# Constant matmuls on TensorE at four waits for a norm and ahead of each attention step of the second block

## The chip, the cores and the metric

## The reference

Two blocks of two layers each run over 512 tokens of width 1024 in float32. What matters here is the norm ahead of each large product, and in the second block two of its three mixers:

```python
def rmsnorm(x, g):
    xf = x.astype(jnp.float32)
    y = xf * lax.rsqrt(jnp.mean(xf * xf, axis=-1, keepdims=True) + NORM_EPS)
    return (y * g.astype(jnp.float32)).astype(x.dtype)
...
    # first block, per layer
    u = rmsnorm(h, attn_norm[l]);  h = h + hybrid_mixer(u, ...)
    u = rmsnorm(h, mlp_norm[l]);   h = h + jnp.square(jax.nn.relu(u @ w_up[l])) @ w_down[l]
...
    # second block, per layer
    q, k, v = (split_heads(t, SB_HEADS) for t in jnp.split(sb_cols, 3, axis=-1))
    o_sb = merge_heads(stick_breaking_attention(q, k, v))
    o_mla = mla_mixer(mla_cols, mla_q_norm, mla_w_uq, mla_kv_norm, mla_w_ukv)
    o_rwkv = rwkv7_mixer(rwkv_cols, ...)
    mix = jnp.concatenate([o_sb, o_mla, o_rwkv], axis=-1) @ w_o
    x = layer_norm(DEEPNORM_ALPHA * x + mix, ln1_g, ln1_b)
    u_act, u_gate = jnp.split(x @ ffn_w_up, 2, axis=-1)
...
def block(qb, start):   # of stick_breaking_attention
    z = jnp.einsum('bhqd,bhkd->bhqk', qb, k).astype(jnp.float32) * scale
    past = kpos[None, :] < qpos[:, None]
    log_keep = jnp.where(past, jax.nn.log_sigmoid(-z), 0.0)
    log_later = lax.cumsum(log_keep, axis=3, reverse=True) - log_keep
    w = jnp.where(past, jnp.exp(jax.nn.log_sigmoid(z) + log_later), 0.0)
    return jnp.einsum('bhqk,bhkd->bhqd', w.astype(v.dtype), v)
```

The MLA mixer is a causal softmax attention of four heads over the same tokens.

## The kernel before, in words

Activations lie transposed, with 8 chunks of 128 channels on the partitions and the 512 tokens along the free axis. A dense product splits weights and activations into a high and a low half and adds three matmuls (`product3`, lines 373 to 375). The eight PSUM banks are filled in turn; a planner (`Banks`) only counts fills, so that a matmul waits for `read[b]` until the last content of its bank has been taken away.

**Norms.** ScalarE squares the chunks, TensorE sums them over channels by a product with a matrix of ones (`norm_sum`, L315; `ln_pe`, L2035), VectorE and ScalarE make the inverse root, then the chunks are scaled and split into `u_hi` and `u_lo`, one by one. The dense product behind it waits for `u_lo`: chunk by chunk in the first block's attention and MLP, for all eight at once in the second block's MLP. The merge block ends with the sum of the MLP's norm, and a barrier of all engines (`close_block`, L177) stands between it and the MLP block; VectorE's reciprocal (L327) is its last work ahead of that barrier.

**The second block's attention** (L1430 to L1672) is a loop over 24 steps, written out, whose order is the program's (`steps2`). It carries 16 units of MLA (head and query tile), one started in each step from step 3 on, and 4 heads of stick-breaking, started at steps 0, 5, 10 and 15. TensorE's work in a step, in this order: scores `z` of a stick-breaking head (L1443); in steps 0 to 3 the queries, keys and values of MLA (L1450 to L1458); the sums over later keys of the head started three steps ago (L1468, called "later" below), which wait for GpSimd's mask (`sb_masked`); the output of the head started five steps ago (L1478), which waits for ScalarE's exponential (`sb_weight`); the scores of an MLA unit (L1490); the transposes of the unit of three steps ago (L1498); the output of the unit of four steps ago (L1509). ScalarE makes for each `z` a chain of Abs, Exp and Ln (L1529 to L1531) and takes MLA's outputs away (L1553), and VectorE makes their low halves (L1665), which frees the bank. In the trace `o2_hi` and `o2_lo` are called `u_hi` and `u_lo`, since they lie in the same place.

Of the kernel before, what the change touches and what calls it, by code (L numbers as in the profile page):

```python
# [16 lines left out]
L = 512  # L17
# [109 lines left out]
def build(nc, d, debug=False, stop=None):  # L127
    ctx = ExitStack()
    with ctx:
# [151 lines left out]
        def bank_to_fill(pe, jobs, name, it=None):  # L281

            b, n, per = jobs.at[name]
            if per:
                pe.wait_ge(read[b], it * per + (n - 1))
            elif n > 1:
                pe.wait_ge(read[b], n - 1)
            return b
# [21 lines left out]
        def norm_sum(pe, jobs, name, sq):  # L310

            b = bank_to_fill(pe, jobs, name)
            for c in range(DC):
                pe.wait_ge(S["squared"], c + 1)
                m = nc.tensor.matmul(ps[:, b, :], ones, sq[:, c % 4, :], start=(c == 0), stop=(c == DC - 1))  # L315
                m.then_inc(full[b] if c == DC - 1 else S["sq_used"], 1)

        def norm_root(act, jobs, name, r):
            act.wait_ge(*read_of(jobs, name))
            nc.scalar.activation(r, r, ACT.Sqrt).then_inc(S["root"], 1)  # L320
# [70 lines left out]
        with nc.Fori(0, DEPTH) as layer:  # L391
# [29 lines left out]
            with nc.Block() as block:  # L421
# [9 lines left out]
                @block.tensor  # L431
                def _(pe, jobs=jobs):
                    norm_sum(pe, jobs, "sum", four)

                    def tile(t):
                        if t % 2 == 0:
                            pe.wait_ge(S["w_lo"], t // 2 + 1)
                        dense_tile(pe, jobs, ("t", t), WA, t // 2, t % 2, S["u_lo"] if t == 0 else None)

                    tile(0)  # L440
                    tile(1)

                    b = bank_to_fill(pe, jobs, "ik_sum")
                    pe.wait_ge(S["ik_squared"], 1)
                    nc.tensor.matmul(ps[:, b, :], blk, iksq, start=True, stop=True).then_inc(full[b], 1)
                    for t in range(2, N_QK):
                        tile(t)

                    for s in range(N_V1):  # L450
                        k = S1_V + s
                        pe.wait_ge(S["w_lo"], k + 1)
                        w_hi, w_lo = (w[:, k % 2, :].rearrange("p (k c) -> p k c", c=256) for w in WA[1:])
                        for tb in range(TB):
                            b = bank_to_fill(pe, jobs, ("v", s, tb))
                            tok = slice(tb, L, TB) if s in (1, 2) else slice(tb * P, (tb + 1) * P)
                            for c in range(DC):
                                m = product3(ps[:, b, 0:256], u_hi[:, c, tok], u_lo[:, c, tok], w_hi[:, c, :], w_lo[:, c, :],
                                             c == 0, c == DC - 1)
                            m.then_inc(full[b], 1)  # L460
# [381 lines left out]
            jobs.plan_body([(w, q, j) for q in range(2) for w in ("gate", "branch") for j in range(3)], DC // 2)  # L842
            for n in range(DC):
                jobs.plan(("wo", n))
            jobs.plan("sum")
            N_C = N_MERGE + N_WO

            def merge_last(j):
# [3 lines left out]
            with nc.Block() as block:  # L852
# [16 lines left out]
                @block.tensor  # L869
                def _(pe, jobs=jobs):  # L870
                    for b in range(8):
                        pe.sem_inc(full[b], 1)
                        pe.sem_inc(read[b], 1)
                    with pe.Fori(0, DC // 2) as it:
                        for q in range(2):
                            for j in range(3):
                                if j != 1:
                                    pe.wait_ge(S["w_lo"], it * 4 + (2 * q + (j == 2) + 1))
                                w_hi, w_lo = (w[:, int(j == 2), (j % 2) * 1024:(j % 2) * 1024 + 1024]
                                              .rearrange("p (k c) -> p k c", c=P) for w in WC[1:])  # L880
                                b = bank_to_fill(pe, jobs, ("gate", q, j), it)
                                for c in range(DC):
                                    m = product3(ps[:, b, :], w_hi[:, c, :], w_lo[:, c, :], u_hi[:, c, :], u_lo[:, c, :],
                                                 c == 0, c == DC - 1)
                                m.then_inc(full[b], 1)
                            w_hi, w_lo = (w[:, 1, 1024:MERGE_B].rearrange("p (k c) -> p k c", c=P) for w in WC[1:])
                            for j in range(3):
                                t0, n = BR[j]
                                b = bank_to_fill(pe, jobs, ("branch", q, j), it)
                                for c in range(n):  # L890
                                    m = product3(ps[:, b, :], w_hi[:, t0 + c, :], w_lo[:, t0 + c, :], o_hi[:, t0 + c, :],
                                                 o_lo[:, t0 + c, :], c == 0, c == n - 1)
                                m.then_inc(full[b], 1)
                    for n in range(DC):
                        if n % 2 == 0:
                            pe.wait_ge(S["w_lo"], N_MERGE + n // 2 + 1)
                        dense_tile(pe, jobs, ("wo", n), WC, n // 2, n % 2, S["m_lo"] if n == 0 else None, x=(m_hi, m_lo), first=1)
                    norm_sum(pe, jobs, "sum", four)

                @block.scalar  # L900
                def _(act, jobs=jobs):
# [79 lines left out]
            with nc.Block() as block:  # L981
# [12 lines left out]
                @block.tensor  # L994
                def _(pe, jobs=jobs):
                    for b in range(8):
                        pe.sem_inc(full[b], 1)
                        pe.sem_inc(read[b], 1)
                    pe.sem_inc(S["slab_used"], 1)
                    with pe.Fori(0, 2) as hf:  # L1000
                        for t in range(HF):
                            if t % 2 == 0:
                                pe.wait_ge(S["w_lo"], hf * NS + (t // 2 + 1))
                            dense_tile(pe, jobs, ("up", t), WF, t // 2, t % 2, S["u_lo"] if t == 0 else None, it=hf)
                        for k in range(HF // 2):
                            pe.wait_ge(S["w_lo"], hf * NS + (HF // 2 + k + 1))
                            w_hi, w_lo = (w[:, k % 2, :].rearrange("p (k c) -> p k c", c=D) for w in WF[1:])
                            for c in range(2):
                                t = 2 * k + c
                                pe.wait_ge(S["hidden_kept"], hf * HF + (t + 1))  # L1010
                                for n in range(DC):
                                    b = jobs.at["down", n][0]
                                    if t == 0:
                                        bank_to_fill(pe, jobs, ("down", n), hf)
                                    f = slice(n * P, (n + 1) * P)
                                    m = product3(ps[:, b, :], w_hi[:, c, f], w_lo[:, c, f], hid_hi[:, t, :], hid_lo[:, t, :],
                                                 t == 0, t == HF - 1)
                                    if t == HF - 1:
                                        m.then_inc(full[b], 1)
                            if k < HF // 2 - 1:  # L1020
                                m.then_inc(S["slab_used"], 1)
# [140 lines left out]
        with nc.Fori(0, DEPTH) as layer:  # L1162
# [247 lines left out]
                    yield m, s  # L1410

            jobs = Banks()
            for k0, (m, s) in enumerate(steps2()):
                if s[0] is not None:
                    for c in range(TB):
                        jobs.plan(("z", s[0], c))
                if k0 < MLA_HEADS:
                    for name in ("qs", "q", "k"):
                        jobs.plan((name, k0))
                    jobs.plan(("mv", k0))  # L1420
                if s[2] is not None:
                    for c in range(TB):
                        jobs.plan(("later", s[2], c))
                if s[4] is not None:
                    jobs.plan(("sb", s[4]))
                if m[0] is not None:
                    jobs.plan(("logits", m[0]))
                if m[2] is not None:
                    jobs.plan(("pt", m[2]))
                if m[3] is not None:  # L1430
                    jobs.plan(("o", m[3]))

            with nc.Block() as block:
                @block.tensor
                def _(pe, jobs=jobs):
                    uq = mla_w[:, 0:1536].rearrange("p (k c) -> p k c", k=2)
                    ukv = mla_w[:, 1536:2048]
                    for k0, (m, s) in enumerate(steps2()):
                        if s[0] is not None:
                            hd = s[0]  # L1440
                            for c in range(TB):
# [638 lines left out]
            with nc.Block() as block:  # L2080
# [17 lines left out]
                def _(pe, jobs=jobs):  # L2098
# [6 lines left out]
                        dense_tile(pe, jobs, ("wo", n), W2, n // 2, n % 2, x=(o2_hi, o2_lo))  # L2105
                    ln_pe(pe, "mean1", 0)
                    ln_pe(pe, "var1", 1)
                    pe.wait_ge(S["u_lo"], DC)
                    with pe.Fori(0, ROUNDS) as it:
                        for j in range(4):  # L2110
# [319 lines left out]
```

## Time and profile before

| | us |
|---|---|
| median of 3 runs (4043.13 to 4050.5) | 4047.05 |
| the profiled execution: its time | 4055.29 |
| its span, first to last instruction | 4053.2 |
| TensorE matmul busy | 3664.8 (90% of the span) |
| TensorE weight load busy | 2877.5 (71%) |
| VectorE busy | 1706.2 (42%) |
| ScalarE busy | 1465.6 (36%) |
| GpSimd busy | 780.4 (19%) |
| mean granted TensorE clock | 0.946 |

A matmul is counted from its issue to its modelled end, and successive ones overlap in the pipeline, so a busy TensorE says where it had work, not how fast it went. A float32 product of 128x512 appears as two MATMUL records. Idle time in brackets, with the engine and the line that ended it, tells what TensorE waited for.

### The profile page before, as it was taken

Reading aid. Unit: us, or ns where it says so; the run is one execution under the profiler, and the core shown is the slowest. Engines: PE = TensorE matmul, PEld = TensorE weight load, DVE = VectorE, ACT = ScalarE, POOL = GpSimd, SP = SyncE. Lnnn points to the kernel's source line nnn. Section 1 sums busy time; section 2 is a strip of 40 time slices with the busy share of each in tenths; the row PEclk is TensorE's granted clock in tenths of the full one; section 3 lists DMA queues with packets and bytes.
Section 4 is the critical chain, followed back from the end, with each engine's and each line's share of the span. In section 5 each row is a group of like instructions: output and inputs, shape, how many; then the busy total and the mean of one; then the engine's idle time right before and its main releaser. Section 6 shows DMA issues by size and latency. Waiting matters only on the chain. (4 is left out here: it accounts for less than half of the span.)

```text
span 4053.2 us, 55186 instructions
## 1 busy us (share of the span) xinstructions
PE 3664.8 (90%) x22392; PEld 2877.5 (71%) x22392; DVE 1706.2 (42%) x2653; ACT 1465.6 (36%) x2242; POOL 780.4 (19%) x445
## 2 busy tenths in 40 slices
PE   6999998999799989989997978679997988969997
PEld 4886686888589658868885748558885746847885
DVE  5539433413263873341312635444422534453433
ACT  4636432323263562232313342233413343223422
POOL 1005200444300340024433320011102321001100
PEclk9999999999899899999998979889998978989999
DMA  3200131222221002222223100112221200012221
GB/s 130 96 1 23 47 108 66 93 98 99 73 94 42 1 23 100 98 73 94 93 72 111 52 0 3 43 55 101 93 94 69 73 0 2 24 62 73 94 103 52
DMA packets 38658, 266.69 MB, mean 66 GB/s; under 512 B 4784, under 2 KB 5040, under 8 KB 7472
## 3 DMA queue, kind: packets, MB, share of 16 engines
q1 hardware_dynamic: 38448, 263.74, 18.5%
q8 instruction: 150, 2.46, 0.3%
q14 instruction: 60, 0.49, 0.0%
HBM read 261.63 MB, written 2.10 MB: 65 GB/s over the span
## 5 line engine op out<-in xcount | busy, mean ns | idle before, releaser
L1067 POOL TENSOR_TENSOR w_lo_f<-raw_f,w_hi_f 128x2048 fp32r<-128x2048 f32 x64 | 296.0, 4625 | 908.5 <-ACT w_hi_f L361 908.5
L373 PE MATMUL ps<-u_hi,w_hi_d 128*128 128x512 f32 x832 | 327.7, 394 | 93.1 <-DVE w_lo_d L367 54.0
L374 PE MATMUL ps<-u_lo,w_hi_d 128*128 128x512 f32 x832 | 326.8, 393 | 0.0
L375 PE MATMUL ps<-u_hi,w_lo_d 128*128 128x512 f32 x832 | 326.4, 392 | 0.0
L730 POOL TENSOR_SCALAR sc<-sc,small 128x768 f32<-128x768 f32 (+4 forms) x144 | 176.5, 1227 | 628.3 <-DVE small L831 627.6
L367 DVE TENSOR_TENSOR w_lo_d<-raw_d,w_hi_d 128x2048 fp32r<-128x2048 f32 x74 | 169.5, 2293 | 283.0 <-ACT w_hi_d L361 283.0
L373 PEld LDWEIGHTS ps<-u_hi,w_hi_d 128*128 128x128 f32 x832 | 158.3, 190 | 129.4 <-DVE w_lo_d L367 55.6
L373 PE MATMUL ps<-u_hi,w_hi_f 128*128 128x512 f32 x512 | 203.2, 397 | 32.5 <-DVE u_lo L351 32.5
L361 ACT ACTIVATE w_hi_d<-raw_d 128x2048 fp32r<-128x2048 f32 x74 | 140.9, 1907 | 247.2 <-PE ps L375 241.3
L361 ACT ACTIVATE w_hi_f<-raw_f 128x2048 fp32r<-128x2048 f32 x64 | 122.5, 1913 | 264.3 <-PE ps L375 249.6
L375 PE MATMUL ps<-u_hi,w_lo_f 128*128 128x512 f32 x512 | 204.2, 399 | 0.0
L374 PE MATMUL ps<-u_lo,w_hi_f 128*128 128x512 f32 x512 | 203.8, 398 | 0.0
L375 PE MATMUL ps<-hid_hi,w_lo_f 128*128 128x512 f32 x512 | 202.4, 395 | 0.0
L374 PE MATMUL ps<-hid_lo,w_hi_f 128*128 128x512 f32 x512 | 201.6, 394 | 0.0
L373 PE MATMUL ps<-u_hi,w_hi_a 128*128 128x512 f32 x432 | 172.4, 399 | 31.0 <-POOL u_lo L351 27.8
L373 PE MATMUL ps<-hid_hi,w_hi_f 128*128 128x512 f32 x512 | 200.1, 391 | 0.0
L373 PE MATMUL ps<-u_hi,w_hi_p 128*128 128x512 f32 x352 | 145.9, 414 | 49.7 <-DVE w_lo_p L1348 46.1
L374 PEld LDWEIGHTS ps<-u_lo,w_hi_d 128*128 128x128 f32 x832 | 158.2, 190 | 33.1
L375 PEld LDWEIGHTS ps<-u_hi,w_lo_d 128*128 128x128 f32 x832 | 158.1, 190 | 33.1
L1078 DVE TENSOR_TENSOR hid<-hid 128x512 f32<-128x512 f32 x64 | 115.5, 1804 | 151.0 <-ACT hid L1054 150.7
L374 PE MATMUL ps<-u_lo,w_hi_a 128*128 128x512 f32 x432 | 169.3, 392 | 0.0
L375 PE MATMUL ps<-u_hi,w_lo_a 128*128 128x512 f32 x432 | 169.3, 392 | 0.0
(373 smaller groups left out, 8512.1 us busy)
## 6 DMA issues: line engine op xcount, KB each, us to landing
raw_d<-in_w SPq DMA_DIRECT2D x74, 1024.0 KB, 4.8
raw_f<-in_w SPq DMA_DIRECT2D x64, 1024.0 KB, 4.8
raw_c<-in_w SPq DMA_DIRECT2D x40, 1088.0 KB, 5.0
raw_a<-in_w SPq DMA_DIRECT2D x36, 1024.0 KB, 4.9
raw_p<-in_w SPq DMA_DIRECT2D x24, 1024.0 KB, 4.9
cst<-in_cst SPq DMA_DIRECT2D x1, 2112.0 KB, 8.1
h<-in_x SPq DMA_DIRECT2D x8, 256.0 KB, 4.7
mla_w<-in_w SPq DMA_DIRECT2D x2, 1024.0 KB, 6.8
```

Source lines behind the costliest of these rows:

```text
L361: nc.scalar.activation(hi[:, k % 2, 0:width], raw[:, k % raw.shape[1], 0:width], ACT.Copy).then_inc(S["w_hi"], 1)
L367: nc.vector.tensor_tensor(lo[:, k % 2, 0:width], raw[:, k % raw.shape[1], 0:width], hi[:, k % 2, 0:width].bitcast(F32), ALU.subtract).then ...
L373: nc.tensor.matmul(out, w_hi, x_hi, start=start, stop=False)
L374: nc.tensor.matmul(out, w_hi, x_lo, start=False, stop=False)
L375: return nc.tensor.matmul(out, w_lo, x_hi, start=False, stop=stop)
L730: nc.gpsimd.tensor_scalar(sc[:, k % 4, 0:w], sc[:, k % 4, 0:w], small[:, 8 + k % 4:9 + k % 4], None, ALU.mult).then_inc(S["scaled"], 1)
L1067: nc.gpsimd.tensor_tensor(WF[2][:, k % 2, :], WF[0][:, k % 2, :], WF[1][:, k % 2, :].bitcast(F32), ALU.subtract).then_inc(S["w_lo"], 1)
L1078: nc.vector.tensor_tensor(x, x, x, ALU.mult).then_inc(S["relu_kept"], 1)
```

## The change

A helper multiplies the matrix of ones by the first 512 columns of the constants, so many times, into a bank that the next real product overwrites. It is called at five places, each once in each of two layers: ten times behind the sum of the attention's norm (first block), six behind the sum of the MLP's norm at the end of the merge block, seven at the head of the MLP block, two at the head of each of the steps 1 to 23 of the second block's attention, and seventeen behind the second sum of the layer norm (second block). No other engine's instructions change.

```diff
+        def keep_busy(b, count):
+
+
+            for _ in range(count):
+                nc.tensor.matmul(ps[:, b, :], ones, cst[:, 0:L], start=True, stop=True)
+
...
                     norm_sum(pe, jobs, "sum", four)
+                    keep_busy(jobs.at["t", 0][0], 10)
...
-            jobs.plan("sum")
+            for name in ("sum", "idle"):
+                jobs.plan(name)
...
                     norm_sum(pe, jobs, "sum", four)
+                    keep_busy(bank_to_fill(pe, jobs, "idle"), 6)
...
                     pe.sem_inc(S["slab_used"], 1)
+                    keep_busy(jobs.at["up", 0][0], 7)
...
             jobs = Banks()
+            first_bank = []
             for k0, (m, s) in enumerate(steps2()):
+                first_bank.append((jobs.next, jobs.fills[jobs.next]))
...
                     for k0, (m, s) in enumerate(steps2()):
+                        if k0 > 0:
+                            b, n = first_bank[k0]
+                            if n > 0:
+                                pe.wait_ge(read[b], n)
+                            keep_busy(b, 2)
...
                     ln_pe(pe, "var1", 1)
+                    b, n, _ = jobs.at["conv", 0]
+                    pe.wait_ge(read[b], n - 1)
+                    keep_busy(b, 17)
                     pe.wait_ge(S["u_lo"], DC)
```

In the changed kernel the line of the helper's matmul is L322, and the lines behind it move by 6 to 17. TensorE's order in steps 3 to 7 of the attention, before (L1468 later, L1490 MLA scores, L1443 `z`, L1478 output, L1498 transposes):

```order
L1468 MATMUL ps<-sp_7362,cst 128x128 x2
L1490 MATMUL ps<-mk,mq 128x128 x2
L1443 MATMUL ps<-sbqk 128x512
...
L1443 MATMUL ps<-sbqk 128x128
L1478 MATMUL ps<-zs_7360,sbv 64x512
...
L1478 MATMUL ps<-zs_7360,sbv 64x128
L1490 MATMUL ps<-mk,mq 128x128 x2
L1498 MATMUL ps<-cst,sc_7350 128x128
```

The same piece of the changed kernel, where L1485 is the old L1468, L1507 the old L1490, L1460 the old L1443, L1495 the old L1478, L1515 the old L1498:

```order
L1507 MATMUL ps<-mk,mq 128x128
L322 MATMUL ps<-cst 128x512 x2
L1507 MATMUL ps<-mk,mq 128x128
L322 MATMUL ps<-cst 128x512 x2
L1460 MATMUL ps<-sbqk 128x512
...
L1460 MATMUL ps<-sbqk 128x128
L1495 MATMUL ps<-zs_7384,sbv 64x512
...
L1495 MATMUL ps<-zs_7384,sbv 64x128
L1507 MATMUL ps<-mk,mq 128x128
L322 MATMUL ps<-cst 128x512 x2
L1507 MATMUL ps<-mk,mq 128x128
L1515 MATMUL ps<-cst,sc_7374 128x128
```

Two constant products now stand ahead of the scores of step 4, of `z` in step 5 and of the scores of step 6; those of step 5 stand ahead of `z`, not between `z` and the output that waits for ScalarE.

TensorE's order at the turn from step 8 to steps 9 and 10, before, with the semaphores that each row waits for:

```order
L1490 MATMUL ps<-mk,mq 128x256 [waits bank1_read]
L1498 MATMUL ps<-cst,sc_7350 128x128 [waits bank2_read,scaled]
L1509 MATMUL ps<-pt_7351,mv 64x128 [waits bank3_read]
L1490 MATMUL ps<-mk,mq 128x256 [waits bank4_read]
L1498 MATMUL ps<-cst,sc_7350 128x128 [waits bank5_read,scaled]
L1509 MATMUL ps<-pt_7351,mv 64x128 [waits bank6_read,bank2_read]
L1443 MATMUL ps<-sbqk 128x512 [waits bank7_read]
```

And in the changed kernel:

```order
L1507 MATMUL ps<-mk,mq 128x256 [waits bank1_read]
L1515 MATMUL ps<-cst,sc_7374 128x128 [waits bank2_read,scaled]
L1526 MATMUL ps<-pt_7375,mv 64x128 [waits bank3_read]
L322 MATMUL ps<-cst 128x512 [waits bank4_read]
L322 MATMUL ps<-cst 128x512
L1507 MATMUL ps<-mk,mq 128x256 [waits bank4_read]
L1515 MATMUL ps<-cst,sc_7374 128x128 [waits bank5_read,scaled]
L1526 MATMUL ps<-pt_7375,mv 64x128 [waits bank6_read,bank2_read]
L322 MATMUL ps<-cst 128x512 [waits bank7_read]
L322 MATMUL ps<-cst 128x512
L1460 MATMUL ps<-sbqk 128x512 [waits bank7_read]
```

The constant products of step 9 now take the wait for bank 4 that the scores had, and the scores stand behind both.

At the turn from the merge block to the MLP block the order was (L315 the norm's sum, L373 the first product of the MLP):

```order
L315 MATMUL ps<-four,cst 128x512 x8
L852 UNCONDITIONAL_BRANCH
L994 UNCONDITIONAL_BRANCH
L1000 UNCONDITIONAL_BRANCH
L1000 ISA
L285 ISA
L373 MATMUL ps<-u_hi,w_hi_f 128x512
```

It is now:

```order
L315 MATMUL ps<-four,cst 128x512 x8
L322 MATMUL ps<-cst 128x512 x6
L860 UNCONDITIONAL_BRANCH
L1003 UNCONDITIONAL_BRANCH
L322 MATMUL ps<-cst 128x512 x7
L1010 UNCONDITIONAL_BRANCH
L1010 ISA
L285 ISA
L379 MATMUL ps<-u_hi,w_hi_f 128x512
```

Six constant products stand ahead of the barrier and seven behind it.

## Rows read from the trace of the kernel before

**Rows 1.** The page: busy time of each engine over the span.
```profile
PE 3664.8 (90%) x22392; PEld 2877.5 (71%) x22392; DVE 1706.2 (42%) x2653; ACT 1465.6 (36%) x2242; POOL 780.4 (19%) x445
```

**Rows 2.** Timeline (start us, us, what, idle before), attention norm, layer 0, PE.
```profile
38.21 0.77 PE L373 MATMUL ps<-u_hi,w_hi_a 128*128 128x512 f32 x1 [11.59 <-POOL u_lo L351]
...
41.50 0.58 PE L373 MATMUL ps<-u_hi,w_hi_a 128*128 128x512 f32 x1
...
49.03 0.50 PE L373 MATMUL ps<-u_hi,w_hi_a 128*128 128x512 f32 x1 [0.26 <-POOL u_lo L351]
```

**Rows 3.** Timeline, MLP norm of the first block, layer 0, PE and DVE.
```profile
685.57 6.60 PE L315 MATMUL ps<-four,cst 128*128 128x512 f32 x15
...
693.59 3.35 DVE L327 RECIPROCAL rstd<-rstd 128x512 f32<-128x512 f32 x1 [0.70 <-ACT rstd L320]
...
708.12 0.76 PE L373 MATMUL ps<-u_hi,w_hi_f 128*128 128x512 f32 x1 [15.95 <-DVE u_lo L351]
...
715.61 0.50 PE L373 MATMUL ps<-u_hi,w_hi_f 128*128 128x512 f32 x1 [0.31 <-DVE u_lo L351]
```

**Rows 4.** Timeline, layer norm of the second block, layer 0, PE.
```profile
2704.14 0.79 PE L373 MATMUL ps<-u_hi,w_hi_d 128*128 128x512 f32 x1 [19.58 <-POOL u_lo L2187]
...
2707.62 0.39 PE L375 MATMUL ps<-u_hi,w_lo_d 128*128 128x512 f32 x1
```

**Rows 5.** Stretches of the attention block (length, busy by engine, clock, DMA).
```profile
2311.40:2344.70 33.30, 31.94 (x88) 12.62 (x88) 15.12 (x30) 15.35 (x22) 5.85 (x13) 1.00 0.00 1
2352.60:2362.80 10.20, 6.50 (x13) 3.68 (x14) 4.81 (x8) 1.27 (x6) 5.35 (x6) 0.50 0.00 0
2369.70:2376.50 6.80, 6.09 (x13) 2.76 (x12) 3.90 (x7) 2.46 (x6) 1.83 (x4) 0.51 0.00 0
2379.90:2393.50 13.60, 11.36 (x26) 6.05 (x27) 4.05 (x11) 7.17 (x17) 3.62 (x6) 0.50 0.00 0
2400.40:2410.60 10.20, 10.20 (x22) 4.93 (x21) 2.81 (x8) 6.32 (x9) 2.51 (x5) 0.50 0.00 0
2420.90:2424.30 3.40, 3.40 (x7) 1.76 (x6) 0.00 (x0) 0.00 (x0) 1.08 (x1) 0.51 0.00 0
2434.50:2437.90 3.40, 3.25 (x5) 1.18 (x6) 0.58 (x2) 1.12 (x4) 0.34 (x1) 0.51 0.00 0
2311.40:2442.60 131.20, 105.80 (x344) 54.55 (x344) 50.18 (x123) 59.12 (x105) 35.41 (x52) 0.82 0.00 1
```

**Rows 6.** Timeline, attention block, layer 0: PE at its waits, and ACT's chain.
```profile
2336.05 4.50 PE L1468 MATMUL ps<-sp,cst 128*128 128x512 f32 x20
...
2344.75 2.37 PE L1478 MATMUL ps<-zs,sbv 128*64 128x512 f32 x8 [1.40 <-ACT zs L1543]
...
2352.62 0.69 PE L1509 MATMUL ps<-pt,mv 128*64 128x128 f32 x2 [3.60 <-ACT pt L1562]
...
2356.99 7.44 PE L1468 MATMUL ps<-sp,cst 128*128 128x512 f32 x20 [3.68 <-POOL sp L1582]
...
2367.34 0.70 PE L1490 MATMUL ps<-mk,mq 96*128 96x256 f32 x2 [2.01 <-DVE u_lo L1665]
...
2376.35 1.27 ACT L1529 ACTIVATE sp<-zs 128x1280 f32<-128x1280 f32 x1 [3.33 <-DVE zs L1608]
...
2382.13 0.66 PE L1509 MATMUL ps<-pt,mv 128*64 128x128 f32 x2 [4.40 <-DVE u_lo L1665]
...
2389.11 6.75 PE L1468 MATMUL ps<-sp,cst 128*128 128x512 f32 x20
...
2399.26 0.91 PE L1490 MATMUL ps<-mk,mq 96*128 96x384 f32 x2 [1.96 <-DVE u_lo L1665]
...
2420.49 1.82 PE L1468 MATMUL ps<-sp,cst 128*128 128x512 f32 x2 [1.14 <-POOL sp L1582]
...
2430.49 0.63 PE L1498 MATMUL ps<-cst,sc 128*128 128x128 f32 x4 [1.60 <-DVE u_lo L1665]
...
2434.65 3.72 PE L1478 MATMUL ps<-zs,sbv 128*64 128x512 f32 x6 [2.52 <-ACT zs L1543]
```

## The prediction

> **What bounds the kernel now.** I read the page's busy shares first: TensorE holds matmuls for 90% of the span and no other engine more than 42% [rows 1], so what is put on TensorE costs unless it falls into one of its waits, and what quickens TensorE pays unless a wait follows. Then the stretches with their granted clock, and last the timeline at the places that the change touches, for two questions: how long TensorE waits there and for whom, and at which of its two levels the clock stands when work resumes.
>
> **The price of one constant product.** It has the shape of the norm's sum, a float32 product of 128x512 in two records. Fifteen such records take 6.60 us, of which the last holds some 0.6 [rows 3]: (6.60 - 0.6) / 14 = 0.43 us a record, 0.86 a product at 2.4 GHz, twice that at 1.2. So ten cost 8.6, seven 6.0, six 5.1, seventeen 14.6, and the pair ahead of a step 1.72. Added in the program: 2 x (10 + 6 + 7 + 17 + 46) = 172 products, 148 us of TensorE at the high clock.
>
> **Attention norm, first block.** TensorE waits 11.59 us and resumes at 1.2 GHz; a product is short again from 41.50 on [rows 2]. Ten products fit into the wait. What a fast clock gives back is nothing: the tile takes its chunks of u_lo one by one, and at 49.03, long after the clock had risen, TensorE still waits for one. GpSimd sets the end of this tile. I take 0 for both layers; between 0 and -0.3.
>
> **MLP norm, first block.** The wait is 15.95 us, from 692.17 to 708.12 [rows 3], with a barrier in it. Again the products start slow, and again it costs nothing: at 715.61, after the slow stretch, TensorE waits 0.31 us for VectorE's u_lo, so it had not fallen behind. The gain is 0. The six products ahead of the barrier end at 692.17 + 5.1 = 697.3, while VectorE's reciprocal, the last work there, ended at 693.59 + 3.35 = 696.94. The barrier comes 0.4 us later, in two layers +0.8; between 0 and +1.4 (a product of slack at 2 x 0.7). The seven behind it take 6.0, or about 9 if the clock has fallen meanwhile, out of the 10 us or so that are left; u_lo is again what is waited for. I take 0.
>
> **Layer norm, second block.** TensorE waits 19.58 us for all of u_lo and then runs at 1.2 GHz from 2704.14 to 2707.6 [rows 4]. Nothing paces it here, so a fast clock would save half of these 3.5 us, 1.75. The seventeen products take 14.6 and leave 5.0 us idle, in which the clock may fall as before: gains that end in a wait of several us are not safe. 0 to -3.5 for two layers; I take -1.7.
>
> **The second block's attention.** It holds 92 of the 172 products, and the sum is decided here. The block of layer 0 lasts 131.2 us, of which TensorE is busy 105.8, so it waits 25.4. In six stretches it ran at 1.2 GHz, busy for 6.50 + 6.09 + 11.36 + 10.20 + 3.40 + 3.25 = 40.8 us [rows 5]; half of that, 20.4, is the most that the clock can return. The 23 pairs add 39.6. If every wait were filled and the clock never fell, the block would be 39.6 - 25.4 - 20.4 = -6.2 us shorter: that is the floor, and the question is how far the true order stays from it.
>
> Step by step, in layer 0 [rows 5, 6]:
>
> - Steps 1 to 5. From the block's start to 2344.70 TensorE is busy but for 1.36 us, and that is the wait of step 5's output, behind `z`. The clock is at 1.00. Five pairs stand ahead of the `z` of step 5 and nothing hides them; ScalarE's chain of Abs, Exp and Ln, on which the next steps hang, starts when VectorE has taken that `z` away. +8.6.
> - Steps 6 to 10. The waits of 3.60 (for ScalarE) and 3.68 (for GpSimd's mask) take the pairs of steps 6 to 8, 5.2 us. The "later" sums behind them took 7.44 us for the same 20 records that took 4.50 at the high clock: -2.9 if the filled waits keep it up. The pairs of steps 9 and 10 come before `z`, but before the `z` of step 10 is used VectorE has other work and ScalarE starts its chain only at 2376.35, and TensorE waits 4.40 us at 2382.13 for what stands behind that chain. I take these pairs as hidden. -2.9, running sum +5.7.
> - Steps 11 to 15. After 2382.13 TensorE runs without a wait to the end of "later" at 2395.9, so the pairs of 11 to 13, 5.2 us, are bare. The 7 us up to 2389.11 are at 1.2 GHz. At the high clock they would shrink by about a third (half less what doesn't scale), 2.4, and the balance be +2.8; with the wait of 4.40 still in front, the pairs may run slow themselves, 10. I take +5. "Later" goes from 6.75 to 4.5, -2.2. The wait of 1.96 at 2399.26 is for a bank; the pair there waits for the same bank, and so does not fill it but stands behind it; it and the pair of step 15 put the next `z` back by 3.4, of which a faster `z` returns about 2.2. +1.2. Running sum +9.7.
> - Steps 16 to 18. Three pairs, 5.2, against waits of about 2 us, 1.14 of it at 2420.49: +3. "Later" faster: -1.3. Running sum +11.4.
> - Steps 19 to 23. The waits of 1.60 and 2.52 nearly take two pairs (+0.9), the output of the last head runs 1.2 faster, the pairs of 21 and 22 are bare (+3.4), and that of step 23 has no work behind it and delays the barrier by some 1.0. +4.1.
>
> That makes +15.5 us in a layer, of 39.6 added. With every uncertain stretch at the high clock it is about +12; with no gain from the clock and the bare pairs of steps 11 to 22 partly at 1.2 GHz about +33. For two layers +31, between +24 and +66, with -12 as the floor that the order excludes.
>
> The page "TensorE: Matmul & The Clock Gate" of the Trainium skill (Part 1, The HAM clock gate) says that activity releases the throttle, and so that constant work would be enough to hold the high clock; the clock of 1.00 in the first 33.3 us of the block, with TensorE busy nearly throughout, agrees [rows 5]. By that rule alone the block would come near the floor, since it counts the clock and not the order. It is the second rival below.
>
> **Sum.** 0 + 0.8 - 1.7 + 31 = +30 us. The profiled execution took 4055.3 us, 2.1 more than its span, and would take 4085. It lies 8.2 above the median of the runs, 4047.05, which is the number to compare with: 4047 + 30 = 4077 us, 0.7% slower.
>
> **The rivals.**
> 1. *The pairs are all but bare and often slow* (for it: the clock stands at 0.50 for 13.6 us around a wait of 4.40 that the change leaves in place, and each pair there would cost 3.4; against it: the pairs are denser work than what they stand among). 2 x 33 = +66, 4113 us.
> 2. *The clock pays* (the other side). The mechanism is the clock in the attention block: 40.8 slow us a layer, 20.4 to win. It decides if more of the waits absorb pairs than I allow: with 20.4 won in full and 24 of the 25.4 us of waits filled, the layer loses nothing but gains 4.8 or so, and the layer norms give their 3.5: 4047 - 10 - 3.5 + 0.8 = 4034 us. The point from which it is faster is 39.6 us covered by both together. Against it stands steps 1 to 5: 8.6 us of pairs where the clock is already high and no wait is.
> 3. *A wash.* Every uncertain stretch runs at the high clock, so a layer is at +12 (above), and of its first 8.6 us and of the 3.4 us of the pairs of 21 and 22 most is caught up, since VectorE and ScalarE are busy for less than half of the block [rows 5] and may stand in nobody's way: a layer at +3, in all +5, 4052 us.
>
> **How the numbers follow.** The forecast 0.66, rival 1 0.12, rival 2 0.10, rival 3 0.12. What a measurement of this kernel tells from no change is about 0.2%, 8 us. Slower takes the forecast and rival 1, and a little of rival 3: 0.80. The same 0.10, faster 0.10. The range is 4052 to 4106 us: the wash is its lower end, and its upper end takes in most of the way to rival 1; some 0.2 is left outside.
>
> **What would show it.** In the profile of the changed kernel, L322 should have 344 records of some 0.43 us pace, the attention block of layer 0 should be about 147 us long, `z` of step 5 should start 8.6 us later from the block's start, the MLP's first product should come at most 0.5 later from the norm's sum, and the first product behind the layer norm should come at the same distance, at either clock. The prediction is wrong if the block is shorter than 137 us or longer than 160, or if the clock is at 1.00 throughout and the gain from it is seen at the end of the block.

## The result and the profile after

The changed kernel takes 4081.56 us (median of 4 runs, 4079.49 to 4087.82), the kernel before 4046.68 in the same series: a ratio of 1.0089, with an interval of 1.0071 to 1.0106, or 35 us more. Forecast were 4077 us and +30. Ratios and intervals, here and below, are those on record for the undisturbed executions of both kernels (the series of the experiments hold one of 4344.53 us and one of 11060.9 us that are left out), and they are not the quotients of the medians beside them. The profiled executions lie only 24.8 us apart (4078.0 and 4053.2 of span): that of before was long for its kernel, as the prediction noted, of which more below.

The first line of the page, to be read beside [rows 1]:

```profile
PE 3780.3 (93%) x22736; PEld 2923.7 (72%) x22736; DVE 1706.6 (42%) x2653; ACT 1466.6 (36%) x2242; POOL 780.4 (19%) x445
```

TensorE has 344 records more, 115.5 us more of busy time, and the other engines are where they were. The 172 products would take 148 us at the high clock; the other 32 us came back from shorter records of other work.

Stretches of the changed kernel in the block of layer 0 (length; busy of PE, PEld, DVE, ACT and POOL; clock; DMA), to be read beside [rows 5]:

```profile
2312.50:2346.00 33.50, 33.46 (x83) 12.47 (x84) 11.44 (x17) 13.58 (x18) 3.78 (x8) 1.00 0.00 1
2380.00:2400.00 20.00, 16.77 (x50) 8.40 (x49) 6.67 (x19) 10.68 (x19) 4.55 (x7) 0.83 0.00 1
2312.50:2461.80 149.30, 134.47 (x436) 66.16 (x436) 50.69 (x124) 59.74 (x105) 35.52 (x52) 0.94 0.00 0
```

The clock of the block rose from 0.82 to 0.94, and the block still went from 131.2 to some 149 us: TensorE's idle time fell from 25.4 to 14.8, not to nothing. Of the 39.6 us that the 23 pairs take at the high clock, the waits took 10.6; busy time rose by 28.7, so faster records of the other work gave back some 11 (an estimate, 39.6 less 28.7).

TensorE at its waits in that block (L322 the constant products, L1460 `z`, L1526 MLA's output, L1485 the sums over later keys, L1495 the output of a stick-breaking head), to be read beside [rows 6]:

```profile
2312.54 0.67 PE L1460 MATMUL ps<-sbqk 64*128 64x512 f32 x1 [1.57 <-PEq L177]
...
2350.69 2.42 PE L1460 MATMUL ps<-sbqk 64*128 64x512 f32 x8
2353.04 2.37 PE L1495 MATMUL ps<-zs,sbv 128*64 128x512 f32 x8
...
2361.35 0.43 PE L1526 MATMUL ps<-pt,mv 128*64 128x128 f32 x2 [1.21 <-ACT pt L1579]
2361.71 1.98 PE L322 MATMUL ps<-cst 128*128 128x512 f32 x4
2365.72 4.60 PE L1485 MATMUL ps<-sp,cst 128*128 128x512 f32 x20 [2.02 <-POOL sp L1599]
...
2373.24 2.85 PE L322 MATMUL ps<-cst 128*128 128x512 f32 x4 [2.01 <-DVE u_lo L1682]
...
2388.41 0.66 PE L1526 MATMUL ps<-pt,mv 128*64 128x128 f32 x2 [3.23 <-DVE u_lo L1682]
2389.00 3.78 PE L322 MATMUL ps<-cst 128*128 128x512 f32 x4
...
2400.30 4.50 PE L1485 MATMUL ps<-sp,cst 128*128 128x512 f32 x20
...
2408.20 3.68 PE L322 MATMUL ps<-cst 128*128 128x512 f32 x4 [1.95 <-DVE u_lo L1682]
...
2424.23 0.84 PE L1526 MATMUL ps<-pt,mv 128*64 128x128 f32 x6 [2.85 <-DVE u_lo L1682]
2425.00 3.42 PE L322 MATMUL ps<-cst 128*128 128x512 f32 x4
...
2463.86 3.70 PE L1862 MATMUL ps<-w4t,cst 128*128 128x512 f32 x8 [1.96 <-DVE w4t L1947]
```

Three things are to be seen. `z` of step 5 follows the pairs without a wait, 38.15 us after the first `z`. The pairs at 2373.24 and 2408.20 wait for VectorE themselves, as those scores did before: they stand behind the wait, not in it. And three pairs took 3.4 to 3.8 us to the modelled end of their last record, where most took 1.98 (2389.00, 2408.20, 2425.00), and a fourth 2.85 (2373.24), each behind a wait that they could not fill.

At the norms of the changed kernel (attention norm, MLP norm, layer norm), beside [rows 2 to 4]:

```profile
38.80 0.47 PE L379 MATMUL ps<-u_hi,w_hi_a 128*128 128x512 f32 x1 [3.01 <-POOL u_lo L357]
...
49.63 0.50 PE L379 MATMUL ps<-u_hi,w_hi_a 128*128 128x512 f32 x1 [0.27 <-POOL u_lo L357]
...
697.32 5.31 PE L322 MATMUL ps<-cst 128*128 128x512 f32 x12
706.35 9.01 PE L322 MATMUL ps<-cst 128*128 128x512 f32 x14 [3.72 <-issue]
714.79 0.79 PE L379 MATMUL ps<-u_hi,w_hi_f 128*128 128x512 f32 x1
...
719.84 0.50 PE L379 MATMUL ps<-u_hi,w_hi_f 128*128 128x512 f32 x1 [0.30 <-DVE u_lo L357]
...
2720.33 0.79 PE L379 MATMUL ps<-u_hi,w_hi_d 128*128 128x512 f32 x1 [5.05 <-POOL u_lo L2207]
2720.92 0.63 PE L380 MATMUL ps<-u_lo,w_hi_d 128*128 128x512 f32 x1
```

In the attention norm the first dense product now runs at the high clock, 0.47 in place of 0.77, and TensorE only waits more often for u_lo. In the MLP norm the seven products took 9.0 us, having started slow, and no longer fitted: the dense product at 714.79 starts 17.31 us after the norm's sum, without a wait, where it was 15.95 before. The 24th dense record nevertheless starts 24.97 after the sum (24.80 before), as in layer 1, where the first came at 16.12: u_lo paces them. Behind the layer norm 5.05 us were left idle, and the dense products start slow again, with records of 0.79 and 0.63.

### The profile page after: what moved, and what is told of

The parts are those of the page before. It is cut to its first block and busy times, and to the rows that moved or that the text cites. A ratio compares the mean times of both kernels' runs of the same rounds, so it can differ in the third digit from the quotient of the medians.

```text
span 4078.0 us, 55874 instructions
## 1 busy us (share of the span) xinstructions
PE 3780.3 (93%) x22736; PEld 2923.7 (72%) x22736; DVE 1706.6 (42%) x2653; ACT 1466.6 (36%) x2242; POOL 780.4 (19%) x445
## 5 line engine op out<-in xcount | busy, mean ns | idle before, releaser
L373 DVE TENSOR_TENSOR w_lo_d<-raw_d,w_hi_d 128x2048 fp32r<-128x2048 f32 x74 | 169.5, 2292 | 283.0 <-ACT w_hi_d L367 283.0
L322 PE MATMUL ps<-cst 128*128 128x512 f32 x344 | 175.9, 652 | 18.4 <-DVE u_lo L1682 10.9
L1088 DVE TENSOR_TENSOR hid<-hid 128x512 f32<-128x512 f32 x64 | 115.5, 1805 | 151.0 <-ACT hid L1064 150.7
```

The lines of the kernel that those rows point to most:

```text
L322: nc.tensor.matmul(ps[:, b, :], ones, cst[:, 0:L], start=True, stop=True)
L373: nc.vector.tensor_tensor(lo[:, k % 2, 0:width], raw[:, k % raw.shape[1], 0:width], hi[:, k % 2, 0:width].bitcast(F32), ALU.subtract).then ...
L1088: nc.vector.tensor_tensor(x, x, x, ALU.mult).then_inc(S["relu_kept"], 1)
```

## The experiments

Each experiment is an edit of the changed kernel. In all but "the norms alone" the products at the norms are taken out as shown for the attention alone (the two with 22 products keep the call behind the layer norm), and the diffs below leave that part out. Times are medians beside the kernel before on the same chip. The traces tell more than the times here: code ahead of the attention that these kernels have in common moved by up to 10 us between profiled executions (the block of layer 0 began between 2308.2 and 2318.2 us in the kernels without products at the norms ahead of it), while in layer 0 a block's inner distances repeat to 0.2 us. So milestones are given in us after the block's first `z`, in layer 0. "Later" 1, 2 and 3 are the sums of steps 8, 13 and 18, w4t is the first product behind the block.

| kernel | z, step 5 | later 1 | z, step 10 | later 2 | z, step 15 | later 3 | w4t | ratio of the time |
|---|---|---|---|---|---|---|---|---|
| before | 29.55 | 45.62 | 57.08 | 77.74 | 90.17 | 109.12 | 133.80 | |
| the change | 38.15 | 53.18 | 67.07 | 87.76 | 102.74 | 123.79 | 151.32 | 1.0089 |
| attention only | 38.15 | 53.18 | 67.07 | 87.74 | 102.72 | 123.77 | 151.31 | 1.0107 |
| norms only | 29.55 | 45.63 | 57.03 | 77.72 | 90.16 | 109.10 | 133.74 | 0.9993 |
| steps 6 to 23 | 29.56 | 46.85 | 62.39 | 81.70 | 94.99 | 116.03 | 143.56 | 1.0059 |
| steps 1 to 5 | 38.14 | 53.17 | 64.40 | 85.06 | 97.50 | 116.36 | 140.97 | 1.0023 |
| steps 11 to 13 | 29.56 | 45.63 | 57.04 | 81.76 | 91.42 | 109.68 | 132.72 | |
| four in place of two | 51.58 | 68.30 | 83.88 | 109.33 | 127.75 | 155.03 | 191.15 | 1.0272 |
| 16 in the waits | 29.55 | 45.62 | 54.24 | 73.90 | 85.17 | 104.59 | 126.00 | 0.9960 |

**The attention alone**, with all products at the norms taken out:

```diff
-                    keep_busy(jobs.at["t", 0][0], 10)
-            for name in ("sum", "idle"):
-                jobs.plan(name)
+            jobs.plan("sum")
-                    keep_busy(bank_to_fill(pe, jobs, "idle"), 6)
-                    keep_busy(jobs.at["up", 0][0], 7)
-                    b, n, _ = jobs.at["conv", 0]
-                    pe.wait_ge(read[b], n - 1)
-                    keep_busy(b, 17)
```

> Only the 23 pairs of the second block's attention, none of the constant products at the norms. Theory of the order (the pairs cost where TensorE has no wait ahead of what others need): +31 us over the kernel before, the whole change but 1; the block of layer 0 about 17 us longer. Rival (the norms carry part of the loss, by the barrier and by products that run slow there): clearly less than the whole change, +20 or under.

Measured: 4081.94 us against 4046.30, a ratio of 1.0107 (1.0080 to 1.0135), +36 us by the medians and +43 (32 to 55) by the ratio, which one execution of 4116.76 draws up, and a block 17.5 us longer. The whole loss is here; the rival falls.

**The norms alone:**

```diff
-                        if k0 > 0:
+                        if False:
```

> Only the products at the norms (10, 6, 7 and 17), none in the attention steps. Theory of the pacing (u_lo sets the end of the first tile at the first block's norms, the layer norm may give up to 1.75 a layer): -1 us, between -4 and +2. Rival (the clock pays wherever a slow stretch is seen: half of 3.3, 6.1 and 3.5 us in each of two layers): -13 us.

Measured: 4041.32, a ratio of 0.9993 (0.9984 to 1.0002), no change that can be told. The trace is finer. From the end of the norm's sum to the 24th dense record it is 23.0 us at the attention norm (23.0 before), 24.97 at the MLP norm (24.80) and 26.57 and 26.55 at the layer norm (26.49 and 26.48). None of the four places gives anything back in this trace, and the MLP norm costs 0.17. At the layer norm that distance varies by itself: in traces without any products there it lies between 26.30 and 27.78. The rival's 13 us fall.

**Steps 6 to 23 alone:**

```diff
-                        if k0 > 0:
+                        if k0 > 5:
```

> Pairs only in steps 6 to 23 of the attention, none at the norms. Theory of the order: these are 36 of the 46 pairs, but half hidden and partly paid back by the clock: +14 us. Rival (every pair costs alike): 18/23 of 31, +24 us.

Measured: 4072.09, a ratio of 1.0059 (1.0046 to 1.0072), +24 us. The blocks of the trace grew by 9.8 us in layer 0 and 7.5 in layer 1, together 17, and the rest of this profile's +23.0 in span lies in code that did not change. Layer 1 is better set beside the same layer of the kernel with the norms alone, whose slow start was as long (13.7 us): 148.63 against 139.30, +9.3. By the block, the pairs of steps 6 to 23 cost more than the 7 that the theory of the order gave, and less than the 13.7 that 18 of 23 equal parts of 17.5 would be. The time is the rival's (+19 to +29 by the interval), the trace lies between the two.

**Steps 1 to 5 alone:**

```diff
-                        if k0 > 0:
+                        if 0 < k0 <= 5:
```

> Pairs only in steps 1 to 5 of the attention, none at the norms. Theory of the order: all bare, 5 x 1.72 in each of two layers, +17 us. Rival (every pair costs alike): 5/23 of 31, +7 us.

Measured: 4056.36, a ratio of 1.0023 (1.0014 to 1.0032), +9 us. `z` of step 5 is 8.59 us late, as forecast for bare pairs, and the block ends 7.2 us late: the five pairs are bare and 1.4 us is caught up behind them, at the `z` of step 10. Five of 23 equal parts would be 3.8. So a pair's place decides what it costs: 1.4 us each in steps 1 to 5 by the block, 0.5 each in steps 6 to 23 (9.8 by 18). The time, though, came out at little more than half of the +17, which lies outside its interval (+6 to +13), and nearer to the rival's +7. The two blocks of the trace give +12 (7.2 and 4.8); with layer 1 set beside that of the norms alone, whose slow start was as long, it is 6.7 there (146.00 against 139.30), and +14.

**Two pairs' worth in place of one**, attention alone:

```diff
-                            keep_busy(b, 2)
+                            keep_busy(b, 4)
```

> Attention only, four products ahead of each step 1 to 23 in place of two, none at the norms. Theory of the order (with two, the waits that can be filled and the clock's return are used up, but for some 9 us a layer): the second pairs add 39.6 - 6 = 33 us to the block of layer 0, to about 184 us, +100 us in all. Rival (a pair costs 0.76 us as measured with two, the rest is covered): 168 us, +70 in all.

Measured: 4160.96, a ratio of 1.0272 (1.0251 to 1.0294), +110 us (the median of before in this series was high, 4054.25; the interval is 102 to 119). The second two products of each step added 191.15 - 151.32 = 39.8 us to the block, as much as the 39.6 that they take at the high clock. The rival falls, and my own 33 was too kind.

```profile
2314.50:2502.00 187.50, 175.94 (x525) 84.19 (x526) 50.37 (x124) 60.50 (x105) 35.43 (x52) 0.93 0.00 1
```

That stretch of the kernel with four (same columns as above) shows 11.6 us idle, against 14.8 with two, at a clock of 0.93 against 0.94. So the waits took 3 us more, and products that ran slow took it back: three of the fours took 5.40 to 6.06 us, where most took 3.60 or 3.70. What products at the head of a step can win is all but used up by the first two.

**Steps 11 to 13 alone:**

```diff
-                        if k0 > 0:
+                        if 11 <= k0 <= 13:
```

> Pairs only ahead of steps 11, 12 and 13 of the attention, none at the norms. Theory of the order (bare pairs, with a clock that they raise a little earlier): the sums of step 13 start 2.8 to 7 us later than 77.7 after the first z, and take 4.5 in place of 6.75. Rival (dense products between the transposes bring the clock up at once and pay for themselves): no later than 78.5.

Measured: the sums of step 13 start at 81.76, 4.02 us late, and take 4.50. That is inside the 2.8 to 7, for bare pairs, and the rival's 78.5 is missed. But the block ends at 132.72, 1.1 us earlier than before. "Later" took 4.50 in place of 6.75, `z` of step 15 2.42 in place of 4.63 and the output behind it 2.34 in place of 4.53, though the wait behind that grew from 1.07 to 3.76. So these three pairs, none of them in a wait, in sum paid for themselves, if barely; the rival's idea holds at the end of the block, where its number does not. These are two layers of one profiled execution (132.72 in both); the kernel has no more than that one time, 4046.83, which tells nothing.

**Behind the layer norm, 22 products in place of 17**, and nothing elsewhere, nor in the attention:

```diff
-                    keep_busy(b, 17)
+                    keep_busy(b, 22)
```

> Only behind the layer norm's second sum in the second block, and 22 products in place of 17 (18.9 of the 19.6 us of the wait, 0.7 left). Theory (with 17 the clock fell in the 5.0 us that were left, and nothing was won): the first dense products now run at 2.4 GHz, the 24th of them starts 1.7 us earlier after the norm's sum than before (26.5 us), -3.5 us in all. Rival (the clock there doesn't depend on the products, or they come to lie in front of the dense product): the same 26.5 or more, 0 to +1 us.

Measured: 4050.10 against 4054.25, a ratio of 0.9996 (0.9983 to 1.0009), not to be told from nothing. The trace shows more:

```profile
2683.87 19.05 PE L322 MATMUL ps<-cst 128*128 128x512 f32 x44
2703.66 0.49 PE L379 MATMUL ps<-u_hi,w_hi_d 128*128 128x512 f32 x1 [0.74 <-POOL u_lo L2203]
2703.99 0.40 PE L380 MATMUL ps<-u_lo,w_hi_d 128*128 128x512 f32 x1
```

The wait is filled but for 0.74 us, the records behind it are at 0.4, and the 24th dense record starts 24.95 and 24.96 us after the sum in the two layers, against 26.49 and 26.48: 1.5 us a layer, and below all of the 26.30 to 27.78 of the traces without products there. The theory holds, at a size that a time of 4050 us doesn't show.

**Products in the waits of the attention**, 16 a layer in place of 46, none at the norms:

```diff
-                        if k0 > 0:
-                            b, n = first_bank[k0]
+                        def idle_fill(k, count):
+                            b, n = first_bank[k]
                             if n > 0:
                                 pe.wait_ge(read[b], n)
-                            keep_busy(b, 2)
+                            keep_busy(b, count)
+                        if k0 in (8, 20):
+                            idle_fill(k0, 3 if k0 == 8 else 2)
...
+                        if k0 in (7, 10, 15):
+                            idle_fill(k0 + 1, {7: 3, 10: 5, 15: 3}[k0])
                         if m[3] is not None:
                             k = m[3]
```

> Attention only, and constant products only in waits of TensorE: three ahead of the output of step 7, three at the head of step 8, five between transposes and output of step 10, three there in step 15, two at the head of step 20; 16 a layer in place of 46, none at the norms. Theory of the order (what hurt was the place of the pairs, what helped was the clock): nothing is delayed, the slow stretches shrink, the block of layer 0 goes from 133.8 to about 127 us, -12 us in all. Rival (the chain of ScalarE, VectorE and GpSimd sets the pace of the steps, and a faster TensorE only waits longer): the block within 1.5 us of 133.8, -2 us in all. Second rival (five products are not enough to keep the clock up among transposes): the stretches around 2382 slow as before, same figures as the first rival.

Measured: 4036.07 against 4054.25, a ratio of 0.9960 (0.9939 to 0.9981), faster than the kernel before by 0.4%, 16 us (8 to 25), with 12 expected. The block of layer 0 ends at 126.00, 7.8 us earlier, with 127 expected. Both rivals fall. Timeline at the waits of steps 7, 8 and 10, and the stretches of the block and of step 10:

```profile
2347.38 2.74 PE L322 MATMUL ps<-cst 128*128 128x512 f32 x6
2350.41 2.84 PE L322 MATMUL ps<-cst 128*128 128x512 f32 x6
2353.87 4.60 PE L1483 MATMUL ps<-sp,cst 128*128 128x512 f32 x20 [0.61 <-POOL sp L1599]
...
2371.22 4.46 PE L322 MATMUL ps<-cst 128*128 128x512 f32 x10
2376.16 0.41 PE L1526 MATMUL ps<-pt,mv 128*64 128x128 f32 x2 [0.48 <-DVE u_lo L1682]
```

```profile
2308.30:2431.60 123.30, 110.13 (x376) 55.60 (x376) 50.16 (x123) 58.98 (x104) 35.41 (x52) 0.92 0.00 1
2371.00:2383.00 12.00, 9.42 (x33) 4.51 (x32) 4.55 (x14) 9.93 (x19) 4.23 (x7) 1.00 0.00 1
```

The waits of 3.60, 3.68 and 4.40 us [rows 6] are filled without making anything late, "later" 1 takes 4.60 in place of 7.44 us, and around step 11 the clock is at 1.00 where it was at 0.50. In the stretch of 123.3 us TensorE is busy for 110.13, of which the 16 products are 13.8 at the high clock; what is left, 96.4, is 9.4 less than the 105.8 before (an estimate), and 7.8 of it is seen at the block's end. The clock is worth that much here. The kernel differs from the change in two things, the place of the products and their number, 16 for 46; that the place alone makes the difference isn't shown by it.

**Both of the last two together.**

> The 16 products in the waits of the attention and the 22 behind the layer norm's sum together. Theory: the sum of both, -15 us. Rival (neither pays, or only one): -2 to -5 us.

Measured: 4039.53, a ratio of 0.9965 (0.9951 to 0.9979), a gain, with the interval at -8 to -20 us. By the ratio it is -14 us, with -15 expected. It is no better than the 16 alone, though the distance at the layer norm was again 24.98 and 24.99; the 3 us that it should add are within the noise.

**Four products more, behind the first `z` of the block**, beside the 16 in the waits:

```diff
+                        if k0 == 0:
+                            keep_busy(jobs.at["qs", 0][0], 4)
```

> The 16 products in the waits of the attention, and four more behind the first z of step 0, none at the norms. In most profiles the layer that starts its attention at 1.2 GHz stays there for some 17 us with TensorE busy throughout, and its first sums over later keys start 31 to 33 us after the first z in place of 24.7. 
Measured: 4037.24 against 4052.42, a ratio of 0.9960 (0.9946 to 0.9974), as with the 16 alone. In layer 0, which started fast, the sums of step 3 came at 28.14, the 3.46 us of the four. In layer 1, which started slow, they came at 31.48, against 29.53 to 32.82 in slow starts with no constant product ahead of these sums. So nothing was won by that time. The "29 or less" was missed and the rival's 34 as well. In this trace the slow stretch lasted 6.8 us, against 10.2 to 17.0 in the eleven slow starts of the other profiles, but its length varies by itself, and one trace does not settle it.

## Why the prediction was right

The total, +30 against +35, the side and the place were right. Point by point:

- *The price of a product* held: twenty records behind the attention norm took 8.58 us, 0.43 each, so that a pair takes 1.72 us at the high clock; it took 3.4 to 3.8 where the clock was low. L322 has 344 records.
- *The attention norm and the MLP norm*: the sizes held. Nothing is gained, since u_lo paces the first tile; 0 was forecast, 0.0 and +0.17 a layer were measured. The barrier cost 0.17 a layer at most in place of 0.4. One sign was missed: the MLP's first product was to come at most 0.5 later and came 1.36 later in layer 0 (0.17 in layer 1). I gave the seven products 10 us or so behind the barrier; they started only 8.87 us after the sum, at 706.35, so that 7.2 were left until u_lo, and they took 9.0. It cost nothing for the same reason, u_lo.
- *The layer norm*: I took -1.7 out of 0 to -3.5. It was 0 or worse: the 24th dense record came at 27.55 and 26.54 in the changed kernel, against 26.49 and 26.48, which is within what this distance varies by. With 5.0 us left idle the records behind started slow (0.79); with 0.74 left, and 22 products, they did not (0.49), so the products left out were the reason.
- *Steps 1 to 5*: +8.6 forecast, +8.60 measured at `z`. Alone, 1.4 of it is caught up by the block's end, which also decides against rival 3, for which most of it had to be.
- *Steps 6 to 10*: running sum +5.7 at the output that waits behind ScalarE's chain; measured 75.87 - 70.76 = +5.1 (2388.41 against 2382.13, each from its first `z`). "Later" 1 went from 7.44 to 4.60. But it did not hold in every kernel. In that with steps 6 to 23 alone the output of step 5 ran slow (4.06 against 2.37), "later" 1 took 6.30, and `z` of step 10 came 5.3 us late. That output stands ahead of every pair of that kernel, and it ran slow (3.73) with the norms alone too, while before it took 2.37 at the same place of the same order: where the clock falls in the block differs from execution to execution, and the traces don't show why.
- *Steps 11 to 15*: +5.7 and +5 make 10.7 ahead of "later" 2; measured +10.0. That it takes 4.5 in place of 6.75 is as forecast.
- *Steps 16 to 18*: this term was mis-sized, and it is most of what the block is off by. Forecast was +12.7 at the start of "later" 3, measured +14.7. The pair of step 16 started behind a wait of 2.85 us, in place of 1.07 before, since TensorE came there faster (the output ahead took 2.37 in place of 4.53, a return that my sum left out and that this wait took back), and ran slow: 3.42. My sum priced it at the high clock.
- *Steps 19 to 23*: +4.1 and the faster "later" before them (-1.3) make +2.8; measured 17.5 - 14.7 = +2.8. That this agrees to the tenth is luck: "later" 3 gave back 1.8 (6.30 to 4.50), and the rest cost 4.6.

In layer 0 the block is 17.5 us longer where 15.5 was forecast. Twice that and some +0.5 for the norms would be 35.5, beside the 35 of the times, but this takes both layers of the kernel before as starting fast, and its trace shows that for one. Rival 2 named the right mechanism for a gain, and the kernel with 16 products in the waits is a gain of that kind: it falls for this change by the 8.6 us ahead of `z` and the other bare pairs, and not because the clock doesn't answer. Rival 1's slow pairs exist, three of 23 and a part of a fourth, at 2373.24.

The two profiles differ by 24.8 us of span: 17.5 in the block of layer 0, 10.1 in that of layer 1 (141.17 to 151.29), and -2.8 in all other code. Layer 1 differs because of the kernel before. There its clock fell 0.6 us after the first `z`, for 17.0 us, and the block ended 7.4 us later than that of layer 0. In the changed kernel such a start costs next to nothing by the end: the profile with the attention alone has it too (34.68 to the sums of step 3, against 29.83), its `z` of step 15 comes at 104.46 in place of 102.72, "later" 3 at 123.82 in place of 123.77, and the block ends at 151.35, as in layer 0 (151.30). So by these traces the change costs 17.5 us beside a layer that starts fast and 10 to 13 beside one that starts slow (141.17 before, 139.30 and 138.62 in the two other kernels without pairs). How often the executions that were only timed start slow isn't on record; if layer 1 does as often as in the profiles, the loss in the blocks is nearer to 29 than to 35, and the agreement of 35.5 with 35 is partly luck.

What stays open is the split of the time between steps 1 to 5 and the rest: the ratios say +9 (6 to 13) and +24 (19 to 29), 33 beside the 36 of the attention alone; the blocks, each beside one that starts alike, say 7.2 + 6.7 = 14 and 9.8 + 9.3 = 19. No run separates them further.

## What to carry to other kernels

Work that is there to hold the clock is surest to be free in a wait, directly ahead of the instruction that waits and into a buffer that is free earlier: 16 such products a layer shortened this block by 7.8 us. At the head of a step it delays all that others need of that step, and then it depends on what runs slow behind it: five bare pairs where the clock was high already cost 7.2 us, three bare pairs among work that ran slow cost nothing by the block's end. Ask first whether anything paces TensorE behind the wait: where chunks of an operand arrive slower than the slow clock eats them, a fast clock earns nothing. And fill the wait nearly to its end: at the layer norm seventeen products that left 5 us idle bought nothing, twenty-two that left 0.74 bought 1.5 us. Where between the two it turns was not tried there; at the attention norm, with 3.01 us left idle, the first dense record took 0.47 us in three of the four layers seen (the change, the norms alone) and 0.66 in the fourth, against 0.77 before.

## What was not expected of the hardware

The clock can stay low with TensorE busy all the time. At the start of layer 1 before:

```profile
3256.50:3274.20 17.70, 17.70 (x24) 5.48 (x24) 4.02 (x7) 7.94 (x8) 2.22 (x4) 0.52 0.01 1
```

Here (columns as above) TensorE had no idle time for 17.7 us and stood at 0.52, with the same narrow products, over 64 rows or 96 columns, that ran at 1.00 in layer 0. The clock was at 1.00 up to 0.6 us after the first `z`, and in the 12 us ahead of that `z` TensorE had been idle for 1.57 us in one piece, in this layer as in layer 0. Which layer starts so differed from profile to profile: layer 1 in ten of twelve, layer 0 in two, with a slow stretch that began 0.6 to 2.6 us after the first `z` and lasted 6.8 to 17.0 us. Beside a fast start of the same kernel it put the sums of step 3 back by 3.3 to 8.1 us, and the end of the block by anything between nothing (the attention alone) and 7.4 us (the kernel before). Why it comes isn't shown.
